# Forget-gate sums by a scan along time, and a new order of sums and weight splits in the recurrent stage

**Trace summary.** One profiled execution on the slowest core, in us unless ns is written; L12 is line 12 of the kernel. 1 busy time (PEld: TensorE's weight loads), 2 busy tenths in 40 slices (PEclk: granted clock), 3 DMA queues, 4 the chain that ended last, 5 costly groups with the idle time before them and its releaser, 6 DMA issues.

```text
span 2392.4 us, 36105 instructions
## 1 busy us (share of the span) xinstructions
PE 2330.9 (97%) x14116; PEld 2022.9 (85%) x14116; DVE 1705.7 (71%) x2117; ACT 1384.3 (58%) x1684; POOL 70.2 (3%) x102
## 2 busy tenths in 40 slices
PE   7999999999999999999999999898999999999998
PEld 6888878888888888888888888787888888889887
DVE  6776778787677667878766876576875677567873
ACT  6554567565465456665655654665654666476652
POOL 3000112000000002000000000000000000000000
PEclk9999999999999999999999999998999999999999
DMA  6655555455555555545555555322555555343553
GB/s 210 196 192 186 177 162 175 153 192 183 193 183 186 193 178 169 164 158 189 184 185 185 185 193 176 106 83 94 191 182 193 158 193 193 137 146 128 190 193 123
DMA packets 344290, 410.32 MB, mean 172 GB/s; under 512 B 7680, under 2 KB 291526, under 8 KB 344176
## 3 DMA queue, kind: packets, MB, share of 16 engines
q1 hardware_dynamic: 339952, 399.30, 50.6%
q0 software_dynamic: 4000, 9.37, 1.4%
q10 hardware_dynamic: 224, 0.07, 0.0%
HBM read 407.51 MB, written 1.20 MB: 171 GB/s over the span
## 4 chain that ended last, share of the span: by engine, by line
PE 84%; DVE 7%; ACT 5%; issue 2%; DMA 1%; SPq 0%; DVEq 0%; ACTq 0%
PE ps L556 49%; PE ps L559 25%; DVE wlo L1752 2%; ACT whi L1195 1%; PE ps L584 1%; PE ps L678 1%; PE ps L585 1%; PE ps L586 1%; PE ps L694 1%; PE ps L707 1%; PE ps L928 1%; PE ps L929 1%; PE ps L927 1%; DMA raw<-in_w_mem_kv 1%; ACT L1186 0%
## 5 line engine op out<-in xcount | busy, mean ns | idle before, releaser
L556 PE MATMUL ps<-h,whi 128*128 128x512 f32 x3680 | 1165.3, 398 | 2.0 <-DVE fz L2365 2.0
L1752 DVE TENSOR_TENSOR wlo<-raw,whi 128x2048 fp32r<-128x2048 f32 x377 | 862.6, 2289 | 286.6 <-ACT whi L1195 285.7
L1195 ACT ACTIVATE whi<-raw 128x2048 fp32r<-128x2048 f32 x377 | 720.9, 1914 | 241.3 <-DMA raw<-in_ffn_w_down 168.6
L559 PEld LDWEIGHTS ps<-h,wlo 128*128 128x128 f32 x3680 | 691.0, 188 | 167.9
L559 PE MATMUL ps<-h,wlo 128*128 128x256 f32 x3680 | 728.7, 279 | 0.0
L556 PEld LDWEIGHTS ps<-h,whi 128*128 128x128 f32 x3680 | 559.5, 188 | 13.1 <-issue 12.1
L556 PE MATMUL ps<-act,whi 128*128 128x512 f32 x1408 | 444.0, 397 | 0.0
L1237 ACT ACTIVATE accT<-ps 128x512 f32<-128x512 f32 x252 | 149.7, 594 | 390.0 <-PE ps L559 389.6
L559 PEld LDWEIGHTS ps<-act,wlo 128*128 128x128 f32 x1408 | 264.8, 188 | 63.4
L559 PE MATMUL ps<-act,wlo 128*128 128x256 f32 x1408 | 280.1, 280 | 0.0
L1761 DVE TENSOR_TENSOR accT<-ps,accT 128x512 f32<-128x512 f32 x212 | 146.5, 691 | 184.4 <-ACT accT L1237 182.6
(11 more groups left out here) (376 smaller groups left out, 2205.0 us busy)
## 6 DMA issues: line engine op xcount, KB each, us to landing
raw<-in_ffn_w_gate SPq DMA_DIRECT2D x88, 1024.0 KB, 5.1
raw<-in_ffn_w_up SPq DMA_DIRECT2D x88, 1024.0 KB, 5.2
raw<-in_ffn_w_down SPq DMA_DIRECT2D x88, 1024.0 KB, 5.0
raw<-in_w_in SPq DMA_DIRECT2D x30, 1024.0 KB, 5.4
raw<-in_w_gate SPq DMA_DIRECT2D x24, 1024.0 KB, 5.1
raw<-in_w_in_a SPq DMA_DIRECT2D x13, 1024.0 KB, 5.1
raw<-in_w_branch SPq DMA_DIRECT2D x12, 1024.0 KB, 5.0
raw<-in_w_o SPq DMA_DIRECT2D x8, 1024.0 KB, 5.5
```

The lines of the kernel that those rows point to most:

```text
L556: mm(dst, whi[:, r, col:col + P], rhs, start=first, stop=False, skip_group_check=True)
L559: return mm(dst[:, 0:SEQ], wlo[:, r, col:col + P], rhs[:, 0:SEQ], start=False, stop=last, skip_group_check=True)
L1195: fn(whi[:, gr % RING, :], raw[:, gr % RING, :], ACT.Copy).then_inc(hi_done, 1)
L1752: v.tensor_tensor(wlo[:, gr % RING, :], raw[:, gr % RING, :], whi[:, gr % RING, :].bitcast(F32), ALU.subtract)\
```

**Old kernel.**

| What | Value |
|---|---|
| median of three runs | 2393.71 us (2391.56 to 2394.15) |
| the profiled execution, its own time | 2394.2 us |
| its span in the profile | 2392.4 us |
| TensorE (PE) busy | 2330.9 us, 97% |
| VectorE (DVE) busy | 1705.7 us, 71% |
| ScalarE (ACT) busy | 1384.3 us, 58% |
| GpSimd (POOL) busy | 70.2 us, 3% |
| moved by DMA | 410.32 MB, mean 172 GB/s |
| TensorE's granted clock, mean | 0.99 |
| chain that ended last | PE 84%, DVE 7%, ACT 5%, issue 2%, DMA 1% |

**Task.**

```python
f = lb[l] + (1.0 - lb[l]) * jax.nn.sigmoid(f_raw.astype(jnp.float32))
q = jax.nn.silu(q_raw.astype(jnp.float32))
o = hgrn2_recurrence(split_heads(q, HG_HEADS), split_heads(1.0 - f, HG_HEADS),
                     split_heads(i_raw.astype(jnp.float32), HG_HEADS),
                     split_heads(jnp.log(f), HG_HEADS))
main = merge_heads(rms_norm_2(o, hgrn_o_gain[l])) * jax.nn.silu(g_raw.astype(jnp.float32))
```

```python
log_f = jax.nn.log_sigmoid(kvf[..., 2 * MAIN_WIDTH:].astype(jnp.float32) + fox_f_bias.astype(jnp.float32))
cum_log_f = jnp.cumsum(log_f.transpose(0, 2, 1), axis=-1)
...
logits = logits + cum_log_f[:, :, start:end, None] - cum_log_f[:, :, None, :end]
causal = jnp.arange(end)[None, :] <= jnp.arange(start, end)[:, None]
p = jax.nn.softmax(jnp.where(causal, logits, -jnp.inf), axis=-1)
```

**Modification.** In the gate stage the running sum is made by a scan on VectorE along time, in the layout in which the logs already lie. GpSimd's DMA queue writes the twelve rows of sums to a table in HBM and reads them back, repeated over the 128 partitions, into fb[:, 1]. TensorE turns the sums (two transposes, as it turned the logs before) to get them per partition; the matmuls with triangular matrices and the row matmuls are gone. VectorE writes fb from SBUF in slots 6 to 9 of the down projection instead of 2 to 5, and for the second block of queries only the first 128 columns.

In the recurrent stage the matmuls of a head's sums stand at the third place of its six instead of the second, behind the second decay block. ScalarE splits a weight slot one slot earlier. VectorE does its part of a split before head work in most slots instead of after it, and the gating of the finished heads in the last two slots is done after the first place instead of the third.

```diff
--- before.py
+++ after.py
@@ -171,12 +171,12 @@
             return [("turn", 0, 0)]
         if j == HEADS:
             return [("sums", j - 1, 0), ("norm", HEADS // 2 - 1, 0)] if i == 0 else []
-        w = {0: [("decay", j, 0)], 1: [("sums", j - 1, 0)], 2: [("decay", j, 1)], 3: [("scores", j, 0)],
+        w = {0: [("decay", j, 0)], 1: [], 2: [("decay", j, 1), ("sums", j - 1, 0)], 3: [("scores", j, 0)],
              4: [("turn", j + 1, 0)], 5: [("scores", j, 1)]}[i]
         if j == HEADS - 1 and i >= 4:
             w = [("scores", j, 1)] if i == 4 else []
-        if i == 1 and j == 0:
-            w = []
+        if i == 2 and j == 0:
+            w = w[:1]
         if i == 3 and j in (2, 4):
             w = w + [("norm", j // 2 - 1, 0)]
         return w
@@ -197,6 +197,7 @@
 
     t5_tab = nc.dram_tensor("t5_tab", [12, 512], F32).ap()
     rpb_tab = nc.dram_tensor("rpb_tab", [DEPTH, 120, P], F32).ap()
+    gate_tab = nc.dram_tensor("gate_tab", [12, SEQ], F32).ap()
 
     with ExitStack() as ctx:
         def sb(name, shape, dt=F32):
@@ -307,9 +308,8 @@
         PTf = at("PTf", 38 * K, [P, 2, 2, TT, SEQ])
         fk = at("fk", 46 * K, [P, 6, SEQ])
         fv = at("fv", 52 * K, [P, TT, 6 * P])
-        fb = at("fb", 58 * K, [P, 12, TT, SEQ])
+        fb = at("fb", 58 * K, [P, TT, 12, SEQ])
         fz = at("fz", 84 * K, [P, 3, SEQ])
-        fln = at("fln", 44 * K, [P, TT, P])
         fdn = at("fdn", 45 * K, [P, TT, 12])
         hkv = at("hkv", 58 * K, [P, KT, 2 * SEQ], F32R)
         caus = at("caus", 82 * K, [P, TT, SEQ])
@@ -358,6 +358,7 @@
         small_exp = sem("small_exp")
         nat_turned, t5_done = sem("nat_turned"), sem("t5_done")
         lb_ready, fz_ready, fz_log, fl_ready = sem("lb_ready"), sem("fz_ready"), sem("fz_log"), sem("fl_ready")
+        gate_out, gate_in = sem("gate_out"), sem("gate_in")
         o_ready, out_sem = sem("o_ready"), sem("out_sem")
         dve_link = sem("dve_link")
 
@@ -518,6 +519,12 @@
                 elif (kind, *arg[:1]) == ("ffn", 5):
                     pool.wait_ge(slot_done, n.g)
                     pool.dma_start(caus[:, :, :], C[:, C_CAUS:C_HOT].rearrange("p (a n) -> p a n", a=TT)).then_inc(hcst_in, 16)
+                elif (kind, *arg[:1]) == ("ffn", 6):
+
+                    pool.wait_ge(fl_ready, 2)
+                    pool.dma_start(gate_tab, fz[P - 12:P, 2, :]).then_inc(gate_out, 16)
+                    pool.wait_ge(gate_out, 16)
+                    pool.dma_start(fb[:, 1], bass.AP(gate_tab.tensor, 0, [[0, P], [SEQ, 12], [1, SEQ]])).then_inc(gate_in, 16)
                 n.g += SLOTS.get(kind, 0)
 
 
@@ -783,31 +790,13 @@
                         turn_rows(sq[:, 4:6, :], 2)
                         qk_norm()
 
-                    def gate_logs():
-
-                        pe.wait_ge(fl_ready, 1)
+                    def gate_totals():
+
+                        pe.wait_ge(fl_ready, 2)
                         fill(6)
                         for t in range(TT):
                             last = nc.tensor.transpose(ps[:, 6, t * P:(t + 1) * P], fz[:, 2, t * P:(t + 1) * P], ident)
                         last.then_inc(filled[6], 1)
-
-                    def gate_totals():
-
-                        pe.wait_ge(drained[6], n.fill[6])
-                        fill(5)
-                        f12 = slice(P - 12, P)
-                        mm(ps[:, 5, 0:12], pre, fln[:, 0, f12], start=True, stop=True)
-                        mm(ps[:, 5, 12:24], one, fln[:, 0, f12], start=True, stop=False)
-                        mm(ps[:, 5, 12:24], pre, fln[:, 1, f12], start=False, stop=True).then_inc(filled[5], 1)
-
-                    def gate_rows(heads):
-
-                        for hh in heads:
-                            b = 4 + hh % 4
-                            fill(b)
-                            col = [fln[:, t, P - 12 + hh:P - 11 + hh].to_broadcast([P, P]) for t in range(TT)]
-                            mm(ps[:, b, 0:SEQ], col[0], cst[:, C_PRE:C_PRE + SEQ], start=True, stop=False)
-                            mm(ps[:, b, P:SEQ], col[1], pre, start=False, stop=True).then_inc(filled[b], 1)
 
                     def pair(i, j):
                         for m in range(2):
@@ -861,12 +850,8 @@
                                     last = product([down(b0 + nt), down(b0 + nt + 1)], r,
                                                    [kk * 512 + nt * P, kk * 512 + (nt + 1) * P], act[:, k, :], False, False)
                                 if arg[0] == 6 and (s, kk) == (1, 1):
-                                    gate_logs()
+                                    gate_totals()
                         last.then_inc(slot_done, 1)
-                        if arg[0] == 6 and 1 <= s <= 4:
-                            if s == 1:
-                                gate_totals()
-                            gate_rows(range(3 * s - 3, 3 * s))
                     n.g += FT // 2
                     n.f += 1
                     n.x += 8 if arg[0] == 4 else 4
@@ -1429,11 +1414,8 @@
                         load_log()
                         fn(fz[:, 1, :], fz[:, 1, :], ACT.Ln, bias=one[:, 0:1]).then_inc(fz_log, 1)
                         rows_out(fv[:, :, 4 * P:6 * P], ps[:, 6, :].rearrange("p (t n) -> p t n", t=TT))
-                        rows_out(fln[:, :, :].rearrange("p t n -> p (t n)"), ps[:, 6, 0:SEQ], scale=-1.0 / SCALE)
                         qk_roots()
-                        n.use(5)
-                        for hh in range(12):
-                            n.use(4 + hh % 4)
+                        n.use(6)
                     n.g += FT
                     n.e += FT
                     n.c += FT
@@ -1582,14 +1564,15 @@
                         fn(yh[:, 2 * p:2 * p + 2, 0:SEQ], sq[:, 2 * p:2 * p + 2, :], ACT.Copy).then_inc(y_hi, 1)
 
                     for s in range(13):
+                        if s < 2:
+                            split(n.g + s + 2, n.g + s + 2)
                         if s == 0:
-                            split(n.g + 2, n.g + 2)
                             mean_log()
                             mean_root()
                         for p in range(3):
                             turn_at(s, p)
-                        if s >= 11:
-                            y_upper(s - 11)
+                            if s >= 11 and p == 0:
+                                y_upper(s - 11)
                         hp, part = ((s - 1) // 3, (s - 1) % 3) if s < 10 else (s - 10, 3)
                         t = accT[:, 1 if part == 2 else s % 2 if part == 3 else 0]
                         if s and part != 1:
@@ -1605,8 +1588,8 @@
                             qk_roots()
                         if s == 0:
                             qk_squares(hqm[:, :, :], (summed, n.e + 1))
-                        else:
-                            split(n.g + s + AHEAD, n.g + s + AHEAD)
+                        elif s < 12:
+                            split(n.g + s + 3, n.g + s + 3)
                     y_upper(2)
                     guard[:] = [None, None]
                     n.post += 9
@@ -2031,37 +2014,41 @@
                         small_vectors()
                     if arg[0] == 6:
                         dve.wait_ge(fz_log, 3)
-                        v.tensor_tensor(fz[:, 2, :], fz[:, 2, :], fz[:, 1, :], ALU.subtract).then_inc(fl_ready, 1)
+                        v.tensor_tensor_scan(fz[:, 0, :], fz[:, 2, :], fz[:, 1, :], 0.0, ALU.add, ALU.subtract).then_inc(fl_ready, 1)
+                        dve.wait_ge(fl_ready, 1)
+                        v.tensor_scalar(fz[:, 2, :], fz[:, 0, :], -1.0 / SCALE, None, ALU.mult).then_inc(fl_ready, 1)
                         n.use(6)
                         qk_norm(fk[:, 4:6, :], gain(1, R_FK))
 
                     def gate_rows(heads):
 
                         for hh in heads:
-                            b = 4 + hh % 4
-                            n.use(b)
-                            dve.wait_ge(filled[b], n.fill[b])
-                            for a in range(TT):
-                                ins = v.scalar_tensor_tensor(fb[:, hh, a, :], ps[:, b, 0:SEQ], fdn[:, 1 - a, hh:hh + 1], caus[:, a, :],
-                                                             ALU.subtract, ALU.add)
-                            ins.then_inc(drained[b], 1)
+                            ins = v.scalar_tensor_tensor(fb[:, 0, hh, :], fb[:, 1, hh, :], fdn[:, 1, hh:hh + 1], caus[:, 0, :],
+                                                         ALU.subtract, ALU.add)
+                        link(ins)
+                        for hh in heads:
+                            v.scalar_tensor_tensor(fb[:, 1, hh, 0:P], fb[:, 1, hh, 0:P], fdn[:, 0, hh:hh + 1], caus[:, 1, 0:P],
+                                                   ALU.subtract, ALU.add)
 
                     n.g += FT
                     n.e += FT
                     n.c += FT
                     n.f += 1
                     for s in range(FT // 2):
```

(42 more changed lines are left out.)

**Predicted.** TensorE, busy for 97% of the span, was taken to set the end. From 2393.7 us, 15.5 us for the gate stage and 6 us for the recurrent stage were subtracted, giving 2372 us, range 2364 to 2381.

**Effect.** Faster: a run takes 1.4% less time than it did.

The changed kernel takes 2360.11 us (median of four runs, 2357.97 to 2360.53) against 2393.93 us for the kernel before in the same comparison: 33.8 us less, a ratio of 0.9858 with a 95% interval of 0.9841 to 0.9875. The forecast was 2372 us, in a range of 2364 to 2381 us.

A forecast was written before the change was run, and what follows sets the result against it.

The forecast's parts named there:

- the stretch gives back about 15.5 us: Gate stage, seventh feed-forward block's down projection: removing small sums and row matmuls frees 32.5 us less 17 us of weight work.
- What was feared of it: Gate stage: the 1.5 MB transfer delays weight loads, TensorE waits some 12 us; with moved splits about 2398 us, slower 0.02.
- the second term of the sum: Recurrent stage: later sums and earlier splits save 6 us of the 11.8 us that TensorE waits.
- some waits would return elsewhere: Recurrent stage: waits alternate between VectorE, ScalarE and TensorE, so only 6 us of 11.8 was counted.
- six waits of about 1.5 us: Recurrent stage: 8.8 us of waits for score sums over six heads; about 1.4 us of matmuls placed before each.
- ScalarE's earlier splits: Recurrent stage: splitting weights earlier on ScalarE should remove part of TensorE's 3.0 us wait for weight splits.
- the half that it took off: Recurrent stage: allowance for waits returning elsewhere, counting 6 us saved of 11.8 us.
- the slow matmuls behind a wait: Gate stage: the removed 32.5 us stretch holds a 4.50 us wait on VectorE and slow matmuls behind it.

**Why the prediction was right in direction and wrong in size.**

The gate stage came out as forecast. The claim was that the removed sums and row matmuls lie on TensorE's path and that the stretch gives back about 15.5 us, 32.5 us less three slots of weight work of 5.7 us each. With the gate part alone the kernel took 2376.04 us against 2391.57 us, 15.5 us less. What was feared of it, that the transfer of 1.5 MB would hold up the weights, did not come: it landed in 7.4 us, the scan took 0.69 us on VectorE, and TensorE shows no wait in that stretch of the changed kernel.

The step that failed is the second term of the sum: for the recurrent stage the prediction took the waits of the profile, 8.8 us for the sums and 3.0 us for a weight split, and counted "6 us of 11.8", since some waits would return elsewhere. The measured gain of the whole change is 33.8 us, so the recurrent stage gave 18.3 us, three times as much, and that term is the whole miss. The traces show in its place 9.1 us less idle time of TensorE in the stage, 6.9 us less busy time, which the sum put at nothing, and 2.0 us more by the end of the output projection behind it, where TensorE no longer waits 1.6 us for VectorE.

Two readings on the way were off as well. The 8.8 us were taken as six waits of about 1.5 us; they are three, of 3.60, 2.85 and 2.39 us. And ScalarE's earlier splits were to shorten the 3.0 us; by themselves they left 3.7 us, and only with VectorE's splits moved too was it 0.6 us.

The main cause is VectorE's order of work. Moving its weight splits (with ScalarE's one slot earlier and the gating of the last two slots) and nothing else took 12.7 us off (2378.85 against 2391.57 us); ScalarE's earlier splits by themselves changed nothing clear of the spread (ratio 0.9993, 0.9983 to 1.0002). The prediction priced the splits by the one wait that the profile names after them, 3.0 us for wlo, the lower part of the weights. But in front of the third head's sums a split of 2.28 us also stood on VectorE ahead of the reduce on which the sums wait. TensorE's wait there is named after the last releaser, the small copy (hrect) behind the reduce. That VectorE had spent 2.28 of the last 4.65 us on a split that TensorE needed only 9 us later is seen in VectorE's own timeline and in the chain of work that ended last. With that split done earlier, TensorE's wait ahead of the third head's sums fell from 3.60 to 1.43 us with the sums left in place, and all waits for sums together from 8.8 to 1.4 us.

The second cause is the later sums. Alone they took off 7.6 us (2383.93 against 2391.57 us): the waits for the sums fell from 8.8 to 1.5 us, and the wait for the last head's products rose from 0.9 to 4.6 us. That waits return elsewhere, as the prediction said, holds for this part, where 7.3 us of waits for the sums went and the idle time in the stage fell by 3.9 us. In the whole change far less returned than the half that it took off: the waits for sums and splits fell from 11.8 to 0.7 us, and TensorE's idle time in the stage by 9.1 us. Together the two parts give 18.3 us, against 12.7 + 7.6 = 20.3 us alone; 2 us are inside the spread of the runs. Each part by itself takes away most of the same 8.8 us; the changed kernel has no wait for the sums left at all.

What the sum left out is that a shorter wait also shortens the work behind it. In the kernel before, the first matmuls after the wait of 3.60 us ran at half of TensorE's clock, the next twelve weight matmuls 0.21 us apart instead of 0.12 us. Over the recurrent stage the granted clock rose from 0.92 to 0.98 with the change, and TensorE's busy time fell by 6.9 us for the same instructions, beside 9.1 us less idle time: 16.0 us of stage. In the gate stage the prediction had counted the slow matmuls behind a wait, as part of the stretch that goes; here it counted idle time only. The Trainium skill, "TensorE: Matmul & The Clock Gate", section "HAM oscillation — how this bites in real kernels", describes a loop in which the wait for a transfer makes the next batch of matmuls start at the lower clock. The trace agrees, here for a wait on VectorE: the granted clock was 0.50 behind the wait of 3.60 us, with 0.69 us for two matmuls, against 0.43 us where the wait had been filled with other matmuls. But the clock is not an independent 6.9 us: with the waits filled by other matmuls, so that the sums started at full clock, and VectorE's order unchanged, the kernel gained only about 2 us (ratio 0.9991, 0.9983 to 1.0). In that run TensorE still waited 3.1 us for the sums behind the added matmuls, and its wait for VectorE's turned logs (hll) rose from 1.0 to 2.0 us. That the faster matmuls pay fully once the other engines arrive earlier too is the reading that fits these runs; no run shows it by itself.

What stays open: VectorE's splits and the earlier gating in the last two slots were not run apart. The trace of the run with both bounds it: the fifth head's sums, which come ahead of the moved gating, already begin 7.7 us earlier (1613.86 against 1621.58 us), so more than half of the 12.7 us belongs to the splits; the rest is the two together.

**What to carry to other kernels.**

A wait is named after its last releaser; to price a reordering, read the timeline of the releasing engine back through the whole wait, beside the chain of work that ended last, and ask which of its instructions the waiter did not need. On an engine that works in order, a long instruction with slack, here a 2.3 us weight split needed 9 us later, belongs behind the short ones on which the busiest engine waits. Moving the consumer back and moving the producer forward can shorten the same waits, so count each wait once; and where TensorE's clock falls in a wait, add the slower matmuls behind it to its price, but only as far as the other engines don't set the pace.

**What the runs showed of the hardware that was not expected.**

Behind a wait of 3.60 us TensorE went on at half clock: in the kernel before, weight matmuls behind it follow each other at 0.21 us until 1589.5 us, and at 0.12 us from 1590.9 us on. The granted clock shows it in the kernel before (columns as for the stage above: PE's busy time and count come first, the granted clock third from the end): 0.50 from the sums to the end of the slow matmuls, 0.67 over the 10 us around them. Where the same wait was filled with matmuls of constants (the last row) it is 1.00:

```profile
1584.00:1589.40 5.40, 5.37 (x22) 5.01 (x23) 2.32 (x2) 2.23 (x4) 0.00 (x0) 0.50 0.00 0
```

```profile
1580.00:1590.00 10.00, 6.40 (x28) 5.74 (x27) 6.56 (x9) 4.21 (x8) 0.00 (x0) 0.67 0.00 0
```

```profile
1580.00:1590.00 10.00, 8.84 (x89) 8.16 (x88) 5.98 (x10) 5.48 (x9) 0.00 (x0) 1.00 0.28 87
```

The 1.5 MB of repeated rows cost TensorE no wait in a stage that already reads about 1 MB of weights in 5.7 us: the DMA queues carried 204 GB/s from 2000 to 2085 us, and TensorE was busy for 84.89 of these 85 us at a granted clock of 1.00.
